# Transposes of x and h by DMA instead of TensorE in an eight-core encoder layer

**Trace summary.** How to read it: one execution, slowest core, us unless ns; L and a number is a source line. 1 busy time by engine, 2 the same in 40 slices (tenths; PEclk the granted TensorE clock), 3 DMA queues, 4 the chain that set the end, 5 groups by cost and what they waited for, 6 DMA issues and landing times.

```text
span 746.0 us, 11754 instructions; the slowest of 8 cores (736.1 to 746.0 us)
## 1 busy us (share of the span) xinstructions
PE 658.3 (88%) x3515; PEld 319.0 (43%) x3584; DVE 370.1 (50%) x612; ACT 348.8 (47%) x565; POOL 282.2 (38%) x310
## 2 busy tenths in 40 slices
PE   0288848699999999999999999999999999998873
PEld 0133323244444444444444444444444444454531
DVE  0366753345545555555545555455555554545432
ACT  0532354355555555555555555555555444444432
POOL 0326620442264225522453235422642254225232
PEclk9997988899999999999999999999999999999997
DMA  6479935722123121222132223222311121113201
GB/s 204 155 208 307 320 118 185 282 85 85 54 97 125 62 84 65 112 84 86 63 122 73 85 84 114 84 87 85 113 58 56 58 85 58 58 58 89 67 31 56
DMA packets 32525, 80.26 MB, mean 108 GB/s; under 512 B 12480, under 2 KB 13248, under 8 KB 32464
## 3 DMA queue, kind: packets, MB, share of 16 engines
q1 hardware_dynamic: 32464, 79.51, 31.6%
HBM read 62.02 MB, written 17.48 MB: 107 GB/s over the span
## 4 chain that ended last, share of the span: by engine, by line
PE 79%; DMA 5%; issue 4%; DVE 3%; ACT 3%; SPq 3%; POOL 2%; DVEq 0%; POOLq 0%; ACTq 0%
PE PB L347 41%; PE PB L400 16%; PE PB L388 14%; PE TR L353 4%; PE PB L414 4%; DMA icnt_sb<-icnt 2%; DMA th<-w_in 1%; SPq L981 1%; DMA xo<-xp 1%; POOL xo L869 1%; PE PB L375 1%; DVE winb L745 1%; DMA xo<-w_out 1%; ACT th L498 1%; SPq L952 0%
## 5 line engine op out<-in xcount | busy, mean ns | idle before, releaser
L347 PE MATMUL PB<-hnT,winb 128*128 128x512 bf16 (+1 forms) x1718 | 370.8, 369 | 9.2 <-DVE hnT L638 8.1
L347 PEld LDWEIGHTS PB<-hnT,winb 128*128 128x128 bf16 x1728 | 163.0, 100 | 191.6 <-issue 25.1
L818 POOL TENSOR_TENSOR st<-st,nh 128x1 f32<-128x1 f32 x99 | 54.3, 549 | 259.6 <-DVE st L620 136.6
L400 PE MATMUL PB<-wgb,hbT 128*128 128x512 bf16 x496 | 117.5, 389 | 8.6 <-DVE hbT L645 6.3
L388 PE MATMUL PB<-woutb,yT 128*128 128x512 bf16 x501 | 117.9, 379 | 2.2 <-DVE yT L738 0.8
L869 POOL TENSOR_TENSOR xo<-xo,th 128x1024 f32<-128x1024 f32 x33 | 77.7, 2354 | 55.1 <-DVE th L659 50.0
L652 DVE TENSOR_TENSOR xo<-PB,xo 128x512 f32<-128x512 f32 x66 | 45.6, 692 | 69.2 <-PE PB L388 68.4
L400 PEld LDWEIGHTS PB<-wgb,hbT 128*128 128x128 bf16 x528 | 51.3, 100 | 65.6 <-issue 13.0
L388 PEld LDWEIGHTS PB<-woutb,yT 128*128 128x128 bf16 x528 | 51.4, 98 | 62.4 <-issue 1.2
L505 ACT ACTIVATE th<-PB,st 128x512 f32<-128x512 f32 x66 | 45.4, 687 | 65.2 <-PE PB L400 60.4
L681 DVE TENSOR_TENSOR UP<-PB,UP 128x512 f32<-128x512 f32 x32 | 22.2, 692 | 91.7 <-PE PB L347 91.7
(11 more groups left out here) (81 smaller groups left out, 597.6 us busy)
## 6 DMA issues: line engine op xcount, KB each, us to landing
xn<-xp SPq DMA_DIRECT2D x32, 512.0 KB, 5.2
xo<-xp SPq DMA_DIRECT2D x32, 512.0 KB, 3.8
yp<-xo SPq DMA_DIRECT2D x32, 512.0 KB, 2.6
xo<-w_in SPq DMA_DIRECT2D x12, 512.0 KB, 8.8
yT<-w_in SPq DMA_DIRECT2D x8, 512.0 KB, 6.7
pin<-ppT SPq DMA_DIRECT2D x8, 512.0 KB, 4.9
xo<-w_out SPq DMA_DIRECT2D x5, 512.0 KB, 5.3
xo<-w_gate SPq DMA_DIRECT2D x5, 512.0 KB, 7.7
```

Of the source, the lines that this page charges most:

```text
L347: mm = e.matmul(dst[:, 0:n], lhsT=winb[:, k, ch * 128:(ch + 1) * 128], rhs=src[:, k, 0:n], start=(k == 0), stop=(k == 7))
L400: mm = e.matmul(b[:, :], lhsT=hbT[:, k, :], rhs=wgb[:, k, hf * 512:(hf + 1) * 512], start=(k == 0), stop=(k == 7))
L818: e.tensor_tensor(out=col, in0=col, in1=nh[:, :], op=ALU.pow).then_inc(done, 1)
```

**Starting point.**

| | before |
|---|---|
| time, median of 3 runs (lowest to highest) | 750.18 us (749.25 to 750.26) |
| the profiled execution's own time / span of its slowest core | 747.57 / 746.0 us |
| busy: TensorE, VectorE, ScalarE, GpSimd | 88%, 50%, 47%, 38% of the span |
| TensorE busy in 160 to 700 us of the span | 531.84 of 540 us |
| DMA engines busy, 60 to 110 us / 160 to 700 us | 76% / 24% |
| chain that ended last: TensorE's share | 79% |
| transposes on TensorE | 272 of `hn`, 264 of `hb` |
| copies of `TR` on VectorE | 33 to `hnT`, 33 to `hbT`, 1 to `hnTh` |

**Task.**

```python
def layer(h, p, ...):
    hn = rmsnorm(h, g_mix)
    proj = hn @ w_in                                  # 1024 -> 3072
    hA, bA, cA, zA, vB, zB = jnp.split(proj, ...)
    yA, new_conv = short_conv_mixer(hA, bA, cA, zA, ...)
    yB, new_pool = pooling_mixer(vB, zB, ...)
    h = h + jnp.concatenate([yA, yB], axis=-1) @ w_out
    gate = jax.nn.sigmoid(rmsnorm(h, g_ple) @ w_ple_gate)
    h = h + (p @ w_ple) * gate
    return h, new_conv, new_pool
# run_trunk: one layer, then a final rmsnorm
```

**Patch.** The PSUM bank `TR`, the identity, the transposes on TensorE and the copies on VectorE go. ScalarE's queue issues `dma_start_transpose` from `hn` to `hnT`, from `hb` to `hbT` and once from the halo rows to `hnTh`, all SBUF to SBUF. The transfer of h is issued right behind its cast; that of `hn` behind the normalizing for the first four blocks, at the end of a step in the first tile, and in the following step behind `conv0` afterwards. TensorE and ScalarE wait on the transfers' semaphores where they waited on the copies and transposes. An eighth bank joins `PB`.

```diff
-        TR = psum("TR", [128, 1024], BF16)
-        NB = 7
+        NB = 8
...
             def gate(q):
-                e.wait_ge(v_oT, q + 1)
+                e.wait_ge(d_to, 16 * (q + 1))
...
                     if c == 0:
-                        e.wait_ge(v_nT, q0[i + 1])
+                        for r in range(2):
+                            e.wait_ge(d_tn[r], 16 * trn_uses(r, q0[i + 1]))
...
-                    if n >= 4 and n in tr_at:
-                        n_transposes(tr_at[n])
...
-                if n in w_at:
-                    o_transposes(w_at[n])
...
         def scalar_program(e):
             def square1(q):
                 e.wait_ge(d_xn[q % NXN], 16 * (q // NXN + 1))
                 if q >= 2:
-                    e.wait_ge(pe_tn, q - 1)
+                    e.wait_ge(d_tn[q % 2], 16 * (q // 2))
...
             def cast_h(q):
 
                 if q >= 1:
-                    e.wait_ge(pe_to, q)
+                    e.wait_ge(d_to, 16 * q)
...
+            def transpose_n(q):
+
+                i = tile_of[q]
+                j = q - q0[i]
+                e.wait_ge(a_hn1, q + 1)
+                if i >= 2:
+                    e.wait_ge(pe_b, 8 * (i - 1))
+                e.dma_start_transpose(out=hnT[i % 2][:, :, j * 128:(j + 1) * 128],
+                                      in_=hn[q % 2][:, :]).then_inc(d_tn[q % 2], 16)
+
+            def transpose_h(q):
+                e.wait_ge(a_hb, 2 * q + 2)
+                if q >= 1:
+                    e.wait_ge(pe_g, 2 * q)
+                e.dma_start_transpose(out=hbT[:, :, :], in_=hb[:, :]).then_inc(d_to, 16)
...
+                if n >= 4 and n in tr_at:
+                    transpose_n(tr_at[n])
                 if n in g_at:
                     tanh(g_at[n])
...
                 if n in w_at:
                     cast_h(w_at[n])
+                    transpose_h(w_at[n])
...
         def vector_program(e):
-            def copy_hnT(q):
...
-            def copy_hbT(q):
...
                 if n - 1 in w_at:
-                    copy_hbT(w_at[n - 1])
                     stat2(w_at[n - 1])
```

More of the change, by code:

```diff
@@ L47, in build @@
     icnt_in = din("icnt", [128, 4, 16])
-    ident_in = nc.dram_tensor("ident", [128, 128], BF16, kind="ExternalInput").ap()
     yp = dout("yp", [NPTOK, D])
@@ L78, in build @@
         icnt = sb("icnt_sb", [128, 4, 16], F32)
-        idb = sb("idb", [128, 128], BF16)
         nh = sb("nh", [128, 1], F32)
@@ L118, in build @@
         pe_hA, pe_hB = sem("pe_haloA"), sem("pe_haloB")
-        pe_th, pe_tn, pe_to = sem("pe_trhalo"), sem("pe_trN"), sem("pe_trO")
+        d_th, d_tn, d_to = sem("d_trhalo"), [sem(f"d_trN{i}") for i in range(2)], sem("d_trO")
         pe_w, pe_g, pe_p = sem("pe_wout"), sem("pe_gate"), sem("pe_ple")
@@ L124, in build @@
         a_sq3, a_th = sem("a_sq3"), sem("a_tanh")
-        v_hst, v_hT, v_hu = sem("v_halost"), sem("v_haloT"), sem("v_halou")
+        v_hst, v_hu = sem("v_halost"), sem("v_halou")
         v_u, v_c1, v_c2, v_y = sem("v_u"), sem("v_conv1"), sem("v_conv2"), sem("v_bconv")
@@ L128, in build @@
         v_s1, v_s2, v_s3 = sem("v_st1"), sem("v_st2"), sem("v_st3")
-        v_nT, v_oT = sem("v_hnT"), sem("v_hbT")
         v_add, v_gp, v_fin = sem("v_add"), sem("v_gateple"), sem("v_fin")
@@ L133, in build @@
         g_p1, g_p2, g_p3, g_add = sem("g_pow1"), sem("g_pow2"), sem("g_pow3"), sem("g_add")
-        N_MISC = 4
+        N_MISC = 3
         def is_s(i):
@@ L244, in build @@
         bank_no, bank_free = {}, []
-        tr_no, tr_free = {}, []
         def use_bank(name, free):
@@ L249, in use_bank @@
             bank_free.append(free)
[L251 to L257, removed]
         for n in range(NALL):
@@ L265, in build @@
                 use_bank(("A", n, 1), (v_u, n + 1))
-                if n >= 4 and n in tr_at:
-                    use_tr(("N", tr_at[n]), (v_nT, tr_at[n] + 1))
             if n == NU:
@@ L289, in build, with trn_uses @@
                 use_bank(("B", n, 1), (a_zb, n + 1))
-                if n < 4 and n in tr_at:
-                    use_tr(("N", tr_at[n]), (v_nT, tr_at[n] + 1))
-            if n in w_at:
-                use_tr(("O", w_at[n]), (v_oT, w_at[n] + 1))
+        def trn_uses(r, q):
+            return len([p for p in range(q) if p % 2 == r])
         def bank(*name):
@@ L338, in take @@
                 return PB[n % NB]
[L340 to L343, removed]
             def proj(dst, ch, src, n, done):
@@ L349, in proj @@
                 mm.then_inc(done, 1)
[L351 to L367, removed]
             def pool_mm(n):
@@ L418, in tensor_program @@
             e.wait_ge(d_misc, 16 * N_MISC)
[L419 to L423, removed]
             for n in range(NALL):
@@ L430, in tensor_program @@
                     if c == 0:
-                        e.wait_ge(v_nT, q0[i + 1])
+                        for r in range(2):
+                            e.wait_ge(d_tn[r], 16 * trn_uses(r, q0[i + 1]))
                     if n < 4:
-                        e.wait_ge(v_hT, 1)
+                        e.wait_ge(d_th, 16)
                         for r in range(2):
@@ L472, in square1 @@
                 if q >= 2:
-                    e.wait_ge(pe_tn, q - 1)
+                    e.wait_ge(d_tn[q % 2], 16 * (q // 2))
                 if q == 1:
-                    e.wait_ge(pe_th, 1)
+                    e.wait_ge(d_th, 16)
                 e.activation(out=hn[q % 2][:, :], in_=xn[:, q % NXN, :], func=AF.Square,
@@ L564, in scalar_program @@
                          scale=sth[0:HALO, :]).then_inc(a_hhn, 1)
+            e.wait_ge(a_hhn, 1)
+            e.dma_start_transpose(out=hnTh[:, :, :], in_=hn[1][0:HALO, :]).then_inc(d_th, 16)
             square1(0)
@@ L567, in scalar_program @@
             scale1(0)
+            transpose_n(0)
             scale1(1)
+            transpose_n(1)
             square1(2)
@@ L571, in scalar_program @@
             scale1(2)
+            transpose_n(2)
             scale1(3)
+            transpose_n(3)
             for n in range(NALL):
@@ L611, in scalar_program @@
                     silu_b(n)
+                if n < 4 and n in tr_at:
+                    transpose_n(tr_at[n])
                 if n == 3:
@@ L756, in vector_program @@
                             op1=ALU.add).then_inc(v_hst, 1)
[L757 to L766, removed]
+            for q in range(q0[1]):
+                stat1(q)
             convert_in(groupsA[0] + groupsB[0])
@@ L779, in vector_program @@
                 if n < NU:
-                    if n >= 4 and n in tr_at:
-                        copy_hnT(tr_at[n])
                     taps(n)
@@ L969, in sync_program @@
             e.dma_start(out=prm[:], in_=prm_in).then_inc(d_misc, 16)
-            e.dma_start(out=idb[:], in_=ident_in).then_inc(d_misc, 16)
             e.dma_start(out=th[0:HALO, :], in_=xp[0:HALO, :]).then_inc(d_halo, 16)
@@ L1051, in _prep_inputs @@
     gfin = np.ascontiguousarray(np.broadcast_to(f(inp["g_final"])[None, :], (128, D)))
-    import ml_dtypes
-    ident = np.eye(128, dtype=np.float32).astype(ml_dtypes.bfloat16)
     icnt_first = np.zeros((128, 4, 16), np.float32)
@@ L1061, in _prep_inputs @@
     shared = dict(w_in=w_in_r, w_out=f(inp["w_out"])[0], w_gate=f(inp["w_ple_gate"])[0],
-                  w_ple=f(inp["w_ple"])[0], pool_w=f(inp["pool_w"])[0], prm=prm, gfin=gfin, ident=ident)
+                  w_ple=f(inp["w_ple"])[0], pool_w=f(inp["pool_w"])[0], prm=prm, gfin=gfin)
     maps = []
```

**Forecast.** TensorE's fixed instruction order was taken as the bound. h's transfer overrunning its window by 0.7 us more than is saved, over 33 steps, gave +23 us, plus 5 us at the start: 778 us, range 716 to 880 us.

**Outcome.** The kernel now needs 0.98% more time.

The changed kernel takes 756.69 us (median of 4 runs, 754.87 to 759.20) against 749.71 us before: a ratio of 1.0098, 95% interval 1.0061 to 1.0135. It is 7 us slower. Some executions run in a second, slower state, in which the cores of one die show a lower granted clock; the time of each kernel given here is the median of the others.

The account below looks back on a forecast made before the run.

Parts of the forecast that it names:

- What the change takes off TensorE: Each step's TensorE transposes: removing them saves 0.44 us for h and 0.65 us for x, 1.09 us of some 19 us.
- The price of the transfer of h: Transposing transfer of one h block, estimated from small-piece transfers: 5.1 to 9.0 us, middle 7.0, overrunning its window by 1.8 us.
- a window that was sized well: From the end of h's cast to the gate that needs hbT: 5.24 us for the transfer to land.
- the sum's +23 us for 33 steps: Net loss over 33 steps: h's transfer overruns its window by 0.7 us more than the step saves.
- The start, sized at 5 us: Start of the run, where weights keep the DMA engines three quarters busy: 5 us added.
- The strongest way to the other side, 719 us,: h's transfer fits its window (5.1 us), TensorE never waits, 5 us at the start; about 719 us; chance of faster 0.40.
- A hold on ScalarE by the issues: Transfers hold up ScalarE's casts, copies and tanh, ordered behind the issue: much slower possible; no separate size or chance.
- The bank: The PSUM bank, like VectorE's copies, is not what the chain lacks; no saving counted.

**Why the prediction was wrong in its size.**

The prediction was slower, 778 us; the kernel is slower, 756.7 us. The direction came out, but by luck: the transfer that was to make every step longer does not, and the loss stands elsewhere.

**The main cause of the measured outcome:** the transfers gain 20 us in the middle and lose more at the two ends (18.4 us at the start, 10.7 us at the end), where the DMA engines are full or the work that covers their landing is missing. With x blocks 0 to 7, the halo, the first block of h and its last five put back on TensorE, and all other transposes left as transfers, the kernel took 724.4 us, against 747.8 us before; the change as a whole took 756.7 us, against 749.7 us before. The start alone put back gave 737.9 us, the end alone 744.6 us.

- *What the change takes off TensorE.* The prediction read 1.09 us a step from the distances between groups of matmuls: 0.44 us for the transposes of h and 0.65 us for those of x. Measured: 0.87 us a step over 23 steps, 20.0 us in all. The mechanism was right, and the 0.65 us was a misread row. The gate's group at 414.28 us of the kernel before shows 15 matmuls, and the next group starts only 3.24 us later, where sixteen take 3.46 us:

```profile
414.28 3.40 PE L400 MATMUL PB<-wgb,hbT 128*128 128x512 bf16 x15
...
417.52 1.03 PE L414 MATMUL PB<-wpb,pT 128*128 128x512 bf16 x4
```

  So the record of its first matmul is missing, the gate started at about 414.06 us, and the eight transposes of x take 0.44 us like those of h. The pooling products, of which each step has one, agree: a step of the kernel before takes 19.24 us with transposes of x and 18.80 us without (591.53 to 610.33 us), and a step of the changed kernel 18.35 us.
- *The price of the transfer of h: the step that failed.* "An estimate of 5.1 to 9.0 us, middle 7.0. That overruns the window by 1.8 us" was made from stores of 512 pieces of a few bytes, extended in proportion to 1,024 pieces. In the middle of the run the transfer lands 3.1 us after its issue (median from 160 to 650 us; 5.4 us at most), within a window that was sized well (5.24 us predicted, 5.22 measured), and of the 26 gates there one waits for it, 0.4 us. So the sum's +23 us for 33 steps was -21.4 us from the 5th step's pooling product to the 32nd's. Small stores of 8 and 60 bytes are no price list for a transfer that moves packets of 249 bytes.
- *Two notes of the Trainium skill bear on that price.* Its page "VectorE: DVE Perf Modes", section "The three transpose paths", gives 1,309 ns for a 128x128 block by DMA; eight in a row would be an estimate of 10.5 us, and the traces have 3.1 us for all eight, so the price does not multiply. The Trainium skill's page "Advanced Engine Details and Errata", section "X-Bar Transpose (TRN2)", says that transposing DMAs are as fast as regular ones; here they held the DMA engines 1.9 times as long per byte (0.82% against 0.43% of the span per MB). On both points the measurement decides, though packets of 249 bytes are compared here with plain ones of 2,459 bytes on average, and no run tells the transposing from the packet size.
- *The start, sized at 5 us, cost 18.4 us.* The price of a transfer is not one number. Where the weights are loading and the DMA engines are 78 to 91% busy, the x transfers took up to 17.9 us, and the first projection waited until 50 us for the fourth (10.6 us). That is the larger part: with halo and x blocks 0 to 7 on TensorE, but the first h by transfer, the kernel took 744.4 us, some 10.6 us less than the changed kernel. The first block of h, whose transfer meets the last weights and the first loads of the new phase, took 11.4 us to land, and putting it back as well is worth some 7 us more. Load alone is the smaller matter: eight extra transfers that no transpose needs, added to the kernel with both ends on TensorE, cost 6.2 us, of which 5.1 us stand behind one issue that held ScalarE 7.2 us.
- *The end was not in the sum at all.* In the sample tile's steps a projection is 128 columns wide: between the output product and the gate there are 32 matmuls of 1.95 us in all instead of 7.07. TensorE waits 3.2 to 5.9 us for `hbT` at four of the last gates. It then runs slower behind these waits: the granted clock was 0.86 from 650 us to the end, 0.91 before, and the last five gate groups took 4.9 to 6.6 us, where 3.6 is the time at 2.4 GHz throughout; before, three of them took 4.8 to 5.3 us. Part of their matmuls ran at 1.2 GHz (0.43 us from one to the next instead of 0.216). From the 32nd pooling product on the changed kernel loses 10.7 us. With the last five blocks of h on TensorE the stretch fell from 92.2 to 80.2 us, and the five gate groups in it from 28.3 to 21.4 us.
- *The strongest way to the other side, 719 us,* assumed that the transfer fits its window. It did in the middle, and with both ends on TensorE the kernel came to 724.4 us; what it missed was the ends, and the transposes of x are worth less than it took.
- *A hold on ScalarE by the issues,* named as the way to much slower, did not come about in the changed kernel: an issue takes 1.23 us of ScalarE's queue (2.6 us at the longest), and the middle gains all the same. The bank was rightly left out: with seven banks instead of eight the changed kernel took 755.1 us. No run tests VectorE's copies alone.

**What to carry to other kernels.**

A step's slack is measured where the step is longest; before work goes from a busy engine to a transfer, look at the first and the last steps too, where the same landing time has less work to hide behind or the DMA engines are full. The choice need not be one for the whole run: the same code path sent block by block to the engine or to the DMA turned 1% slower into 3% faster. A small change in the total can be two large ones of opposite sign, and a product that comes once a step, followed through both traces, shows it in a few lines.

**What the runs showed of the hardware.**

- A transposing transfer of 128x1024 bf16, SBUF to SBUF, has no single price. In the middle of the changed kernel, with the DMA engines 41% busy, those of h landed 3.1 to 5.4 us after their issue (median 3.1) and those of x 3.7 to 8.7 us (median 5.8); in the step at 410 us the one of x is issued at 421.73 us, behind two loads of 512 KB issued at 420.95 and 421.37 us. Up to 150 us, among the weight loads, they took 3.1 to 17.9 us.
- Its packets hold 249 bytes, and per byte it holds the DMA engines 1.9 times as long as this kernel's plain transfers, whose packets average 2,459 bytes.
- Its issue keeps ScalarE's queue 1.23 us, against 0.33 us for a plain load on SyncE's queue; two issued 1.8 us apart among the first loads, with none waiting for the other, held the queue 7.16 us at the second.
